# Expert weights on ScalarE: made for two slots at a time

### Which function is being tuned?

```python
def block(args):
    xb, eb, gb = args
    act = jax.nn.gelu(jnp.einsum('thkd,td->thk', u[eb], xb))
    return jnp.einsum('thk,thkd->td', (gb * act).astype(xb.dtype), v[eb])
```

### Which lines change?

ACT does nothing at an even slot. At an odd slot it waits for both dots, runs one gelu over the two columns, then the two gates, each with its own scale, and then the diagonals of those of the two slots that TensorE adds. The counts of the semaphores stay as they were.

```diff
--- before.py
+++ after.py
@@ -1453,16 +1453,20 @@
 
     def weigh(self, act, rnd, r, layer, diagonal):
         nc = self.core.nc
-        n = rnd * RING + r
-        act.wait_ge(self.dot_done, n + 1)
-        nc.scalar.activation(self.wt[:, r:r + 1], self.wt[:, r:r + 1], ACT.Gelu_apprx_tanh).then_inc(self.gelu_done, 1)
-        act.wait_ge(self.gelu_done, n + 1)
-        gate = self.gates[:].rearrange("p t k -> p (t k)")[:, bass.ds((rnd - layer * TILES * (SLOTS // RING)) * RING + r, 1)]
-        nc.scalar.activation(self.wt[:, r:r + 1], self.wt[:, r:r + 1], ACT.Copy, scale=gate).then_inc(self.wt_done, 1)
-        if diagonal:
-            act.wait_ge(self.wt_done, n + 1)
-            nc.scalar.activation(self.diag[:, r, :], self.core.env["ident"][:], ACT.Copy, scale=self.wt[:, r:r + 1]
-                                 ).then_inc(self.diag_done, 1)
+        if r % 2 == 0:
+            return
+        n = rnd * RING + r - 1
+        act.wait_ge(self.dot_done, n + 2)
+        nc.scalar.activation(self.wt[:, r - 1:r + 1], self.wt[:, r - 1:r + 1], ACT.Gelu_apprx_tanh).then_inc(self.gelu_done, 2)
+        act.wait_ge(self.gelu_done, n + 2)
+        for i in range(2):
+            gate = self.gates[:].rearrange("p t k -> p (t k)")[:, bass.ds((rnd - layer * TILES * (SLOTS // RING)) * RING + r - 1 + i, 1)]
+            nc.scalar.activation(self.wt[:, r - 1 + i:r + i], self.wt[:, r - 1 + i:r + i], ACT.Copy, scale=gate).then_inc(self.wt_done, 1)
+        for i in range(2):
+            if diagonal[i]:
+                act.wait_ge(self.wt_done, n + 1 + i)
+                nc.scalar.activation(self.diag[:, r - 1 + i, :], self.core.env["ident"][:], ACT.Copy, scale=self.wt[:, r - 1 + i:r + i]
+                                     ).then_inc(self.diag_done, 1)
 
     def sum_rows(self, pe, r, count):
 
@@ -1579,7 +1583,7 @@
 
             self.add_up_to(eng, max(q * SLOTS, n - 1) if at >= self.TURN_BEHIND else min(q * SLOTS, n - 1))
         elif name == "scalar":
-            self.weigh(eng, rnd, r, layer, self.owners[n] == "tensor")
+            self.weigh(eng, rnd, r, layer, [o == "tensor" for o in self.owners[max(n - 1, 0):n + 1]])
         else:
             if at == 0:
                 self.open_sum(eng, q)
@@ -1656,7 +1660,7 @@
                         for late in range(RING - self.ADD_BEHIND, RING):
                             add(late)
                 elif name == "scalar":
-                    self.weigh(eng, i, r, layer, r in self.on_pe)
+                    self.weigh(eng, i, r, layer, (r - 1 in self.on_pe, r in self.on_pe))
                 elif r in self.on_pe:
                     self.sum_rows(eng, r, (i - at) * len(self.on_pe) + before + self.on_pe.index(r) + 1)
         return (last - 1, mine[-1]) if mine else None
```

### Where does the old version spend its time?

The page is one execution under the profiler, slowest core; times in us unless marked ns, Lnnn a source line. Parts: engine busy times, 40 slices in busy tenths (PEclk is TensorE's granted clock), DMA queues, the critical chain, the costliest instruction groups (busy, mean ns, idle before and its releaser), DMA issues.

```text
span 4652.5 us, 33905 instructions
## 1 busy us (share of the span) xinstructions
PE 2974.9 (64%) x9295; PEld 1569.9 (34%) x9295; DVE 3172.1 (68%) x6186; ACT 1445.6 (31%) x4073; POOL 1613.6 (35%) x1284
## 2 busy tenths in 40 slices
PE   7452955457677876545663656555578477766665
PEld 1251533423543321224331442334435353322222
DVE  0127756667569885676967868777769778866766
ACT  0111242124123331162323513243249223333222
POOL 0002323111333444343433324433433344455553
PEclk9675978778888998768986779767887789988888
DMA  6345968655798999889997999968989899999998
GB/s 230 119 154 209 390 258 317 249 194 198 300 365 348 407 409 383 368 338 395 419 376 291 365 367 399 403 268 338 418 349 339 325 389 418 381 422 422 409 422 372
DMA packets 234034, 1572.54 MB, mean 338 GB/s; under 512 B 31716, under 2 KB 35624, under 8 KB 58888
## 3 DMA queue, kind: packets, MB, share of 16 engines
q0 software_dynamic: 184320, 1342.26, 71.5%
q1 hardware_dynamic: 49544, 228.32, 12.7%
HBM read 1567.23 MB, written 3.24 MB: 338 GB/s over the span
## 4 chain that ended last, share of the span: by engine, by line
DMA 36%; DVE 24%; PE 23%; ACT 6%; issue 6%; POOL 2%; DVEq 1%; SPq 1%; PEldq 0%; ACTq 0%; PEld 0%; POOLq 0%
DMA core_ring<-in_l_uv,core_experts 21%; DVE core_ring L1437 6%; PE sum_rows L1472 6%; DVE core_yv L1446 4%; DMA mod_w<-in_l_w_mod 3%; PE mod_ps L311 2%; PE s_in_ps L426 2%; POOL core_ring L1429 2%; PE s0b_query_pq L1225 2%; ACT L1458 1%; DVEq L155 1%; DMA p_in_w<-in_l_w_in 1%; PE s0b_gla_pd L743 1%; PE p_in_ps L426 1%; PE s0b_out_po L497 1%
## 5 line engine op out<-in xcount | busy, mean ns | idle before, releaser
L1429 POOL DMA_INDIRECT core_ring<-in_l_uv,core_experts x1280 | 1613.4, 1260 | 3007.2 <-PE sum_rows L1472 1266.6
L1437 DVE CUSTOM_DVE_ANT_0 core_ring<-core_ring,core_hc 128x1024 f32<-128x1024 f32 x1280 | 1550.5, 1222 | 632.9 <-DMA core_ring<-in_l_uv,core_experts 405.1
L1472 PE MATMUL sum_rows<-core_ring,core_diag 128*128 128x512 f32 x2720 | 1508.8, 699 | 663.6 <-ACT core_diag L1464 515.1
L1472 PEld LDWEIGHTS sum_rows<-core_ring,core_diag 128*128 128x128 f32 x2720 | 557.3, 219 | 1501.9 <-ACT core_diag L1464 837.4
L1458 ACT ACTIVATE core_wt<-core_wt 128x1 f32<-128x1 f32 x1280 | 257.5, 201 | 1844.8 <-DVE core_wt L1437 1733.5
L1446 DVE SCALAR_TENSOR_TENSOR core_yv<-core_ring,core_wt,core_yv 128x1024 f32<-128x1024 f32 x600 | 768.5, 1281 | 43.8 <-ACT core_wt L1461 43.2
L1461 ACT ACTIVATE core_wt<-core_wt,core_gates 128x1 f32<-128x1 f32 x1280 | 376.8, 294 | 64.9
L1464 ACT ACTIVATE core_diag<-core_ident,core_wt 128x128 f32<-128x128 f32 x680 | 273.0, 402 | 22.2
L311 PE MATMUL mod_ps<-mod_w,mod_silu 128*2 128x512 f32 x384 | 184.6, 642 | 69.4 <-DMA mod_w<-in_l_w_mod 69.2
L1458 ACT ACT_TABLE_LOAD x112 | 143.7, 1283 | 51.7 <-SPq L165 38.4
L300 DVE TENSOR_TENSOR mod_m<-mod_m,mod_ps 2x512 f32<-2x512 f32 x24 | 16.2, 674 | 151.5 <-PE mod_ps L311 151.5
(11 more groups left out here) (736 smaller groups left out, 3164.7 us busy)
## 6 DMA issues: line engine op xcount, KB each, us to landing
mod_w<-in_l_w_mod SPq DMA_DIRECT2D x24, 2048.0 KB, 8.0
core_ring<-in_l_uv,core_experts POOLq DMA_INDIRECT x1280, 12.2
p_query_w<-in_l_peer_wq SPq DMA_DIRECT2D x32, 512.0 KB, 6.9
p_in_w<-in_l_w_in SPq DMA_DIRECT2D x5, 1664.0 KB, 7.3
s_in_w<-in_l_w_in SPq DMA_DIRECT2D x5, 1664.0 KB, 10.8
p_out_w<-in_l_w_out SPq DMA_DIRECT2D x8, 1024.0 KB, 10.6
s0a_query_w<-in_l_peer_wq SPq DMA_DIRECT2D x16, 512.0 KB, 7.6
s0b_query_w<-in_l_peer_wq SPq DMA_DIRECT2D x16, 512.0 KB, 8.3
```

Source lines behind the costliest of these rows:

```text
L1429: nc.gpsimd.indirect_dma_start(self.ring[:, r, :], None, core.a[f"l{layer}_uv"], bass.IndirectOffsetOnAxis(ap=self.experts[:, t, n:n + 1], ...
L1437: nc.vector.tensor_tensor_reduce(self.ring[:, r, 0:D], self.ring[:, r, 0:D], self.hc[:], 1.0, 0.0, ALU.mult, ALU.add, self.wt[:, r:r + 1]) ...
L1472: mm = nc.tensor.matmul(self.py[:, c * 512:(c + 1) * 512], self.diag[:, r, :], self.ring[:, r, D + c * 512:D + (c + 1) * 512], start=False ...
```

### How fast was the old version?

| | before |
|---|---|
| runs | 4656.57, 4656.49, 4644.45 us, median 4656.49 |
| profiled execution | 4654.32 us, span 4652.5 us |
| PE busy | 2974.9 us (64%) |
| DVE busy | 3172.1 us (68%) |
| ACT busy | 1445.6 us (31%) |
| POOL busy | 1613.6 us (35%) |
| gathers' DMA queue | 1342.26 MB, 71.5% of the 16 engines' span |
| DMA over the span | 1572.54 MB, mean 338 GB/s |
| chain that ended last | DMA 36%, DVE 24%, PE 23%, ACT 6%, issue 6% |

### What was predicted before the run?

The prediction took gathers to bound the expert loop and ACT to be near the limit in the attention stages. A gain of 28 us there less 17 us at tile turns made 11 us less, 4645 us, range 4605 to 4682.

### Faster or slower?

Slower: a run takes 1.3% more time than it did.

The changed kernel takes 4715.68 us (median of four runs, 4700.16 to 4722.72) beside 4656.53 us for the kernel before: a ratio of 1.0134, 95% interval 1.0107 to 1.0161, so 59 us slower. The forecast was 4645 us, with a range of 4605 to 4682.

What follows compares the result with a forecast made beforehand.

Steps and rivals of the forecast that it cites:

- ACT, not the gathers, is near the limit: Attention stages: ACT busy 54.14 of 60 us, or 64.11 of 90, with DMA at 0.92 and 0.72, so ACT bounds them.
- how many loads go: Attention stages: about 18 of 72 round trips of ACT's table go, 46 us of ACT, plus the gelus saved.
- the saturated loop is indifferent: Expert loop: gathers bound it, so one gelu fewer and longer holds of slots 4 and 6 count for nothing.
- the tile turns: Tile ends after a loop: slot 6's gate and matmuls precede slot 7's, about 2.3 us a turn; 17 us taken overall.
- the refilling ring: Tile turns: some 2 us more a turn when the ring refills, because slot 4 waits for dot 5.
- The rival that came: Woven stages: held-back even slots make VectorE and row sums wait for ACT, freeing rings late; 4686 us, chance of slower 0.26.
- the attention gain: Attention stages: 60% of the 46 us of saved table time taken as gained, 28 us.

### Why was the prediction wrong?

**The main cause.** ACT now weighs two slots at a time, so every even slot's weight is put off until after the next dot. In the stages where slots are woven into foreground work, that often falls into the batch behind the next unit of this work, and VectorE, which comes to add that slot, waits for ACT: 43.2 us of such waits became 102.3. In the four attention stages they went from 9.7 to 43.6 us. VectorE is the busiest of the compute engines there (149 of 172 us in the last one), and the stages grew from 444.8 to 476.6 us, by nearly the added wait. With the pairs kept and VectorE's add merely one dot later, such waits fell to 19.6 us in the whole kernel and to none in the attention stages, these took 439.2 us, and the kernel took 4673.38 us, 23 us above the kernel before as measured beside it, instead of 59. The same later add in the kernel before changed nothing (0.9994). With pairs in the woven stages alone the kernel lost 58 us.

**The step that failed: "ACT, not the gathers, is near the limit" in the attention stages.** From it the prediction took 60% of the saved table time, 28 us, as gained. It was read from ACT being busy 54.14 of 60 us in one stretch; the same row had VectorE at 55.21. With the gelu left out of the kernel before, all 140 table loads of the four attention stages went, 180 us of ACT's time, and these stages became 16.3 us shorter (444.8 to 428.5). In the last of them ACT's busy time fell by 78 us and the stage by 3.4. So ACT's table time is worth about a tenth of itself there, and the 44 us that the pairs saved some 4 us by that share (an estimate from these figures), not 28. Against them stood 34 us of new waits of VectorE in the same stages, which the forecast sum had put at nothing.

**Right: how many loads go.** The prediction counted 18 round trips of the table, one load for the exponential and one for the gelu, from 1.5 slots a head; 17 loads of each kind went. ACT turned the time into waiting: in the last attention stage its waits for VectorE's maximum rose from 24.5 to 60.0 us.

The Trainium skill, "ScalarE: Activation LUTs", section "Rules for kernel authors", tells to group work by table set and do all of one set before switching. The loads here fell as this rule would have it, yet the time rose, since the grouping was bought by making a result later.

**Right: the saturated loop is indifferent.** The prediction counted nothing for the expert loop, where the gathers set the pace. Its DMA share stayed at 1.01 and 422 GB/s, and VectorE ran 153 instructions in 160 us before and after.

**Right in kind, but too dear: the tile turns.** The prediction charged 17 us for the ends of tiles, where slot 6's row sums now stand in front of slot 7's. With pairs in the loop alone the kernel lost 8 to 10 us (1.0018). At one turn the row sums on the chain took 3.4 us more, 5.40 us for eight matmuls in place of 1.98 for four, where the prediction had 2.3 for a gate and the row sums; TensorE's granted clock was lower over the eight (0.68 beside 1.00). The 2 us a turn charged for the refilling ring were not measured by themselves.

**The rival that came, underpriced.** The prediction named a way to a slower kernel: held-back even slots make VectorE and the row sums wait for ACT's next foreground work, so that ring places come free late. VectorE's wait is what came; the late places weighed less, as the later add made them later still and yet took time off. At 4686 us the rival let the attention gain fall to nothing and charged the turns alone; it put no price on the wait itself. The trace of the kernel before had what was needed to price it: VectorE already waited 30 times for a gated weight, and in one head of the last attention stage the weight was ready only some 3 us early, with about 4 us from one head's batch to the next.

**What a wait is worth.** VectorE's new waits came to 59 us in the whole kernel, and so did the loss, but a wait is not worth its length everywhere. The later add took such waits in the kernel before from 43.2 to 4.8 us and won nothing, as VectorE then waited 75 us longer for gathers. In the attention stages the two went together: 9.7 us of waits with 444.8 us in the kernel before, 43.6 with 476.6 in the changed one, and none with 442.5 and 439.2 when the later add was made in each of them.

**Left open.** With pairs and later adds the kernel is still 23 us above the kernel before (17 by the ratio 1.0037). The loop has 8 to 10 of it. The remaining 9 to 13 were not separated. The profile of that kernel is 12 us longer than that of the kernel before, and 11 of them lie in the stretch from the last stage's load of keys to the final store, which holds the last two selection stages and the loop. The selection stages, where TensorE adds every slot and the even diagonals also come a dot later, were not run alone.

### What carries over to other kernels?

Batching small operations on one engine makes the first result of each batch later; before doing it, find who reads that result and how far behind it reads. If the reader is the engine with the least slack, the batch can cost more than it saves, unless the reader is moved back by as much as the batch delays; even then the pairs gained nothing here. A busy share near 90% doesn't say that an engine is the limit: compare it with the other engines' shares in the same row, or take the work out and see whether the stage shrinks.

### What did the runs show of the hardware?

The last attention stage issued the same 564 matmuls before and after, but TensorE was busy 132.15 us before and 148.28 us after, and its granted clock fell from 0.78 to 0.70 of full speed:

```profile
3500.26:3689.19 188.93, 148.28 (x564) 101.42 (x564) 150.29 (x272) 108.35 (x228) 55.20 (x49) 0.70 0.72 264
```

With pairs and later adds the stage was as short as before, the clock was 0.76 and TensorE's busy time 135.74 us. So the lower clock went with the stretched stage and mostly left with it; how much of the 17 us it made itself was not separated. A lower clock did not by itself make a stage long: in the second attention stage the kernel with later adds had 0.69 and took 89.3 us, the changed kernel had 0.73 and took 96.0.

A change of ACT's table showed as the load and hardly more: the operation ahead of it ended at 3564.17 us, the load of 1283 ns began at 3564.19, and the gelu behind it ran at 3565.49, 1.30 us later. The Trainium skill, "ScalarE: Activation LUTs", section "What ACT_TABLE_LOAD costs", gives about 1283 ns for the load, with which the trace agrees, and a drain of about 1380 ns besides. No such drain is seen between the load and its neighbours here, and the measurement decides.
